# DeltaNet: chain links one place later around the first two merges, a copy moved into the next step, the last step's weights split sooner

**Profiler page.** One profiled execution on the slowest core, in us unless ns is written; L12 is line 12 of the kernel. 1 busy time (PEld: TensorE's weight loads), 2 busy tenths in 40 slices (PEclk: granted clock), 3 DMA queues, 4 the chain that ended last, 5 costly groups with the idle time before them and its releaser, 6 DMA issues.

```text
span 831.0 us, 19772 instructions; the slowest of 8 cores (823.8 to 831.0 us)
## 1 busy us (share of the span) xinstructions
PE 778.4 (94%) x7180; PEld 650.3 (78%) x7180; DVE 587.6 (71%) x950; ACT 471.9 (57%) x824; POOL 46.3 (6%) x64
## 2 busy tenths in 40 slices
PE   4988999999999999998999999999999999799995
PEld 3876788888888888886778899867787987588873
DVE  4447777676868677776666477689858864889877
ACT  4343646455564646465432655586767665666764
POOL 1002020202020010202000000000000000000000
PEclk9998999999999999999999999999999999899998
DMA  8500101010010101021213475456779994699991
GB/s 262 187 27 27 52 28 53 28 53 26 29 51 28 37 18 53 28 79 32 99 54 100 145 255 168 175 198 223 259 235 296 318 347 151 219 288 343 329 339 77
DMA packets 34125, 118.69 MB, mean 143 GB/s; under 512 B 4208, under 2 KB 5616, under 8 KB 34032
## 3 DMA queue, kind: packets, MB, share of 16 engines
q1 hardware_dynamic: 33024, 113.78, 41.5%
q0 software_dynamic: 1008, 3.67, 1.7%
HBM read 116.91 MB, written 0.52 MB: 141 GB/s over the span
## 4 chain that ended last, share of the span: by engine, by line
PE 73%; DVE 9%; DMA 7%; issue 6%; ACT 4%; DVEq 0%; ACTq 0%; SPq 0%
PE PP L233 7%; PE PP L235 7%; PE PP L234 7%; PE PP L254 5%; PE PP L255 5%; PE PP L256 5%; PE DB L878 4%; PE ai_p L233 2%; PE ai_p L235 2%; PE ai_p L234 2%; DVE wlo L228 2%; DMA qT<-in_weights 2%; PE ai_p L254 2%; PE DA L564 2%; PE ai_p L256 2%
## 5 line engine op out<-in xcount | busy, mean ns | idle before, releaser
L228 DVE TENSOR_TENSOR wlo<-raw,whi 128x1024 fp32r<-128x1024 f32 x114 | 136.9, 1221 | 49.2 <-ACT whi L223 47.4
L223 ACT ACTIVATE whi<-raw 128x1024 fp32r<-128x1024 f32 x114 | 117.8, 1055 | 21.9 <-DMA raw<-in_weights 16.1
L233 PE MATMUL PP<-xh,whi 128*128 128x512 f32 (+2 forms) x320 | 125.0, 391 | 1.4 <-ACTq L1295 0.7
L235 PE MATMUL PP<-xh,wlo 128*128 128x512 f32 (+2 forms) x320 | 116.1, 363 | 0.0
L234 PE MATMUL PP<-xl,whi 128*128 128x512 f32 (+2 forms) x320 | 115.9, 362 | 0.0
L254 PE MATMUL PP<-whi,xh 128*128 128x512 f32 x166 | 69.4, 418 | 5.8 <-DVE wlo L228 4.5
L235 PEld LDWEIGHTS PP<-xh,wlo 128*128 128x128 f32 x320 | 60.5, 189 | 10.0
L233 PEld LDWEIGHTS PP<-xh,whi 128*128 128x128 f32 x320 | 60.9, 190 | 8.5 <-issue 1.8
L255 PE MATMUL PP<-wlo,xh 128*128 128x512 f32 x166 | 66.4, 400 | 0.0
L256 PE MATMUL PP<-whi,xl 128*128 128x512 f32 x166 | 66.3, 400 | 0.0
L234 PEld LDWEIGHTS PP<-xl,whi 128*128 128x128 f32 x320 | 61.1, 191 | 6.3
(11 more groups left out here) (414 smaller groups left out, 1800.0 us busy)
## 6 DMA issues: line engine op xcount, KB each, us to landing
raw<-in_weights SPq DMA_DIRECT2D x153, 512.0 KB, 5.2
pr<-in_weights SPq DMA_DIRECT2D x20, 512.0 KB, 10.3
oa<-in_weights SPq DMA_DIRECT2D x10, 512.0 KB, 10.4
qT<-in_weights SPq DMA_DIRECT2D x10, 512.0 KB, 10.2
ga<-in_weights SPq DMA_DIRECT2D x10, 512.0 KB, 10.3
xn<-in_x_frame SPq DMA_DIRECT2D x8, 512.0 KB, 12.4
turned_p<-in_ln_g POOLq DMA_DIRECT2D x3, 512.0 KB, 5.3
turned_p<-in_ln_b POOLq DMA_DIRECT2D x3, 512.0 KB, 6.5
```

The source lines that it names most:

```text
L223: act.activation(split_part(k, u, 0), tiles(k.raw[raw_slot(u)]), ACT.Copy).then_inc(k.w_rounded, 1)
L228: dve.tensor_tensor(split_part(k, u, 1), tiles(k.raw[raw_slot(u)]), split_part(k, u, 0).bitcast(F32), ALU.subtract).then_inc(k.w_split, 1)
L233: pe.matmul(out, w_hi, x_hi, start=first, stop=False)
L235: return pe.matmul(out, w_lo, x_hi, start=False, stop=last)
```

**Starting point.**

| | before |
|---|---|
| median of 3 runs | 833.92 us (833.48 to 835.67) |
| the profiled execution | 832.06 us, span of its slowest core 831.0 us |
| spans of the cores | 823.8 to 831.0 us |
| granted TensorE clock, mean of a core | 0.986 to 0.990 |
| PE (TensorE) busy | 778.4 us, 94% |
| PEld (weight loads, beside PE) | 650.3 us, 78% |
| DVE (VectorE) busy | 587.6 us, 71% |
| ACT (ScalarE) busy | 471.9 us, 57% |
| chain that ended last | PE 73%, DVE 9%, DMA 7%, issue 6%, ACT 4% |

**Computes.**

```python
def unit_lower_inverse(n):          # chunks of 64
    t = jnp.eye(C, dtype=n.dtype) + n
    p = n
    for _ in range(int(math.log2(C)) - 1):
        p = p @ p
        t = t + t @ p
    return t

    kb = k * beta[..., None]
    n = -jnp.einsum('bhncd,bhnsd->bhncs', kb, k) * dec_strict
    t = unit_lower_inverse(n)
    ...
    def step(state, xs):
        u_n, w_n, qk_n, qd_n, kd_n, gt_n = xs
        v_new = u_n - jnp.einsum('bhcd,bhde->bhce', w_n, state)
        o_n = jnp.einsum('bhcd,bhde->bhce', qd_n, state) + jnp.einsum('bhcs,bhse->bhce', qk_n, v_new)
        state = gt_n[..., None, None] * state + jnp.einsum('bhcd,bhce->bhde', kd_n, v_new)
        return state, o_n
```

**Modification.** Three things are moved:

- On TensorE each share around the two merges now stands ahead of its link: v5 comes after the share, s5 after the second product of the first merge, r6 after the next share, v6 after the first product of the second merge, and s6 (link 19) after a share. ScalarE's and VectorE's sides of the links move with them, and ScalarE's SiLU of the keys now stands ahead of v6.
- ScalarE's copy of the second half of the projected values (`copy_proj(act, h, V, 1)`) goes from the end of a step to the next one, behind the exponentials of the query row.
- Unit V_UNITS + 2 is rounded and split at the end of step 6, not in step 7; V_UNITS + 3 is split in round 0 of step 7, not in round 2.

```diff
--- before.py
+++ after.py
@@ -889,9 +889,8 @@
                     last = pe.matmul(HALVES[1][B32[e + 1], c * SUB:(c + 1) * SUB],
                                      ch(nT[b], c)[B32[e], B32[e + 1]], d32[B32[e], c, :], start=True, stop=True)
             last.then_inc(s.u32_done, 1)
+            share()
             link(slot(5, 0))
-            share()
-            link(slot(5, 1))
             pe.wait_ge(s.u32_copied, g + 1)
             for c in range(TT):
                 o = slice(c * SUB, (c + 1) * SUB)
@@ -899,9 +898,9 @@
                     pe.matmul(DC[B32[e], o], u32[B32[e + 1], c, :], pd[B32[e + 1], c, 1, :], start=True, stop=True)
                 last = pe.matmul(DC[B32[1], o], pd[B32[1], c, 1, :], u32[B32[1], c, :], start=True, stop=True)
             last.then_inc(s.x32_done, 1)
+            link(slot(5, 1))
+            share()
             link(slot(6, 0))
-            share()
-            link(slot(6, 1))
 
 
             pe.wait_ge(s.ta_done, g + 1)
@@ -912,8 +911,9 @@
                 last = pe.matmul(HALVES[1][BLOCKS[0], o], nx[BLOCKS[1], c, :], ta[BLOCKS[1], 4 + c, :], start=True, stop=True)
             first.then_inc(s.u64_done, 1)
             last.then_inc(s.u64_done, 1)
+            link(slot(6, 1))
+            share()
             link(19)
-            share()
             pe.wait_ge(s.silu_done, 3 * g + 3)
             pe.wait_ge(k.chain.t_diagonal, 2 * g + 2)
             for c in range(4):
@@ -1048,6 +1048,8 @@
                 o = slice(c * n, (c + 1) * n)
                 last = act.activation(qd[b][:, c, o], DA[:, QROW][:, o], ACT.Exp)
             last.then_inc(s.aq_exp, 1)
+            if g > 0:
+                copy_proj(act, g, V, 1)
             for j in range(2):
                 o = slice(j * HALF, (j + 1) * HALF)
                 act.wait_ge(s.x1_ready, 2 * g + j + 1)
@@ -1062,7 +1064,6 @@
             copy(nx[BLOCKS[1], :, :], tiles(nT[b][:, :])[BLOCKS[0], 4:8, BLOCKS[1]])
             copy_proj(act, h, K, 0)
             if h == HEADS:
-                round_unit(k, act, V_UNITS + 2)
                 round_unit(k, act, V_UNITS + 3)
             for r in range(5):
                 link(slot(r, 0))
@@ -1083,10 +1084,10 @@
             for e in range(2):
                 copy(ta[B32[e], 0:4, B32[e]], d32[B32[e], 0:4, :])
                 copy(ta[B32[2 + e], 4:8, B32[e]], d32[B32[e], 4:8, :])
-            link(slot(5, 0))
             for e in range(4):
                 copy(tiles(nT[b][:, :])[B32[e], :, B32[e]], pd[B32[e], :, 1, :])
-            link(slot(5, 1))
+                if e == 1:
+                    link(slot(5, 0))
             act.wait_ge(s.x32_done, g + 1)
             corner = tiles(DC[:, 0:2 * P], SUB)
             copy(ta[B32[1], 0:4, B32[0]], corner[B32[1], 0:4, :])
@@ -1094,11 +1095,10 @@
             copy(tiles(nT[b][:, :])[B32[0], :, B32[1]], corner[B32[0], :, :]).then_inc(k.chain.t_diagonal, 1)
             act.wait_ge(k.chain.t_diagonal, 2 * g + 2)
             copy(nx[BLOCKS[0], :, :], tiles(nT[b][:, :])[BLOCKS[1], 4:8, BLOCKS[1]])
-            link(slot(6, 0))
             if h < HEADS:
                 round_unit(k, act, 3 * h + 4)
+            silu(act, h, K)
             link(slot(6, 1))
-            silu(act, h, K)
             act.wait_ge(s.u64_done, 2 * g + 1)
             copy(u64[BLOCKS[1], 0:4, :], tiles(HALVES[0][BLOCKS[1], 0:2 * P], CHUNK)).then_inc(s.u64_copied, 1)
             act.wait_ge(s.x64_done, 2 * g + 1)
@@ -1115,7 +1115,8 @@
             act_rows(act, h)
             if h < HEADS:
                 round_unit(k, act, 3 * h + 5)
-            copy_proj(act, h, V, 1)
+            if h == HEADS - 1:
+                round_unit(k, act, V_UNITS + 2)
 
         def dve_keys(dve, h, j):
 
@@ -1201,8 +1202,8 @@
                     conv(dve, h, K, (r - 3,))
                 if r == 3 and h < HEADS:
                     rest_unit(k, dve, unit(h, V))
-                if h == HEADS and r in (0, 2):
-                    rest_unit(k, dve, V_UNITS + 2 + r // 2)
+                if h == HEADS and r == 0:
+                    rest_unit(k, dve, V_UNITS + 3)
                 if h == HEADS and r in LATE_SPLITS:
                     rest_unit(k, dve, V_UNITS + SPLIT_SLOTS + LATE_SPLITS.index(r))
                 link(slot(r, 1))
@@ -1210,16 +1211,14 @@
             for e in (1, 3):
                 last = dve.tensor_copy(u32[B32[e], :, :], tiles(HALVES[1][B32[e], 0:2 * P], SUB))
             last.then_inc(s.u32_copied, 1)
-            link(slot(5, 0))
             conv(dve, h, K, (2,))
-            link(slot(5, 1))
             dve.wait_ge(s.x32_done, g + 1)
             dve.wait_ge(s.d_turned, g + 1)
             dve.tensor_copy(tiles(nT[b][:, :])[B32[2], :, B32[3]],
                             tiles(DC[B32[2], 0:2 * P], SUB)).then_inc(k.chain.t_diagonal, 1)
+            link(slot(5, 1))
+            conv(dve, h, K, (3,))
             link(slot(6, 0))
-            conv(dve, h, K, (3,))
-            link(slot(6, 1))
             if h < HEADS:
                 rest_unit(k, dve, 3 * h + 4)
             dve.wait_ge(s.u64_done, 2 * g + 2)
@@ -1244,6 +1243,8 @@
             dve_rows(dve, h)
             if h < HEADS:
                 rest_unit(k, dve, 3 * h + 5)
+            if h == HEADS - 1:
+                rest_unit(k, dve, V_UNITS + 2)
 
         def pool_keys(pool, h):
```

**Forecast.** TensorE was taken to set the DeltaNet stage's pace, with only small stops in its order to win. Copy 3 us, links 1.5 us and last step's weights 2.5 us sum to 7 us: 827.0 us predicted, between 822.5 and 831.5 us.

**Outcome.** The edit hardly moved the run time (-0.43%).

| | before | after |
|---|---|---|
| median of 5 runs | 833.92 us (832.92 to 835.67) | 830.23 us (829.06 to 831.97) |
| ratio, 95% interval | | 0.9957 (0.9943 to 0.9971) |
| the profiled execution | 832.06 us | 829.06 us |
| spans of the cores | 823.8 to 831.0 us, mean 826.8 | 820.8 to 828.0 us, mean 825.3 |
| chain that ended last | PE 73%, DVE 9%, DMA 7%, issue 6% | PE 83%, DVE 6%, ACT 4%, issue 4%, DMA 2% |

The slowest core, which is the kernel's time, is 3.7 us faster in the median; the mean of the cores' spans in the profiled executions fell by 1.5 us.

A forecast was written before the change was run, and what follows sets the result against it.

The forecast's parts named there:

- last step's weights: Last DeltaNet step: TensorE's 2.5 us wait for a weight split goes when rounding and rest come a step earlier; 2.5 us gained.
- The copy moved out of the step's start: Step starts: the s link no longer waits for ScalarE's copy, 0.4 to 0.6 us in six of seven steps; about 3 us.
- The links around the merges: Both merges: shares ahead of v5 and r6 cover their waits, less a new stop at r7; net gain about 1.5 us.
- The 0.9 us wait: Around the merges: link r6 waited once for 0.9 us, and a share put in front of it was to help.
- the price of the new stop: At r7, only four transposes after s6: VectorE's update of the state may stop it about 0.2 us a step.
- the gain reaches the end: Stages behind DeltaNet, bound by TensorE and loads that follow freed buffers: nearly all of the 7 us should reach the end.
- The way to the other side: r7's stop grows to 0.5 us in seven steps, the last step's 2.5 us is eaten; ends meet at 834.5 us.

**Why the prediction was right in direction and range, and too high in its sum.**

The forecast was 827.0 us, 6.9 us less than before, in a range of 822.5 to 831.5. It came out at 830.23 us, 3.7 us less: the direction was right, and the sum was nearly twice what was gained. **The main cause of the gain is the last step's weights.** With them moved alone the kernel had a ratio of 0.9954 (0.9929 to 0.9979) to before and the last of the DeltaNet's eight steps fell from 41.7 to 39.6 us; with everything else of the change but them the ratio was 1.0004 and the last step took 42.3 us. In a step, the state of one head goes round a chain of products: an r link multiplies by the state, a v link by the inverse, an s link makes the update; r1 is the r link of chunk 1.

- **The last step's weights, counted at 2.5 us: right in size, but partly by luck.** TensorE waited 2.49 us for VectorE's split of one weight unit. With that split made a step earlier, the wait is gone and the last step went from 41.69 to 39.23 us, 2.46 us. What I did not see is that in the kernel before half of the cores then ran 3.4 us at 1.2 GHz, which cost them about 1.5 us more (42.4 against 40.9 us), and that about 0.8 us of the wait is given back, most visibly at the first s link of that step, whose wait for ScalarE grew from 0.35 to 0.75 us because a rounding took the copy's place. On cores without the low clock the last step fell by 1.7 us, on those with it by 3.2; that the mean of the two is the 2.5 us of the forecast is luck. The Trainium skill, "TensorE: Matmul & The Clock Gate", Part 1, names the two rates, 1.2 GHz for an engine that has been idle and 2.4 GHz for a busy one; the trace agrees, with a granted clock of 0.5 behind the 2.49 us wait on cores 0, 3, 4 and 6, while cores 1, 2, 5 and 7 kept 1.0 behind the same wait.

- **The copy moved out of the step's start, counted at 3 us: mis-sized threefold.** ScalarE's copy stood ahead of the first s link of each step. I took the whole stop ahead of that link, 0.4 to 0.6 us, as gained. The stop did go, 3.5 us in six steps on core 4. But the r link behind it needs the state that VectorE copies from that product, and VectorE does a weight unit's split and four tiles of other work first; its own wait appeared and r links took 1.9 us back. With the copy alone the steps were 0.16 us shorter each, not 0.5, about 1 us in six steps, and the last step was 0.7 us longer, since seven of eight cores got the low clock there. The ratio was 1.0003.

- **The links around the merges, counted at 1.5 us: worth nothing.** Two things failed. The 0.9 us wait that I took for link r6, and counted as a gain, is no stop of r6:

```profile
404.63 0.46 PE L555 MATMUL DA<-K,dn_kbg 128*128 128x128 f32 x2 [0.91 <-DVE K L618]
```

In the timeline of before (core 3) that is r4 in the rounds of the last step, a link which the change does not move; ahead of r6 the matmul stood 0.04 us and its weight load 0.12 us a step. The other thing was the price of the new stop. I had named it (link r7 behind s6 with only four transposes between) and put it at 0.2 us a step. It measured 0.40 us in a middle step and 0.76 in step 1, about as much as the stops of the loads ahead of v5 (0.40 us) and r6 (0.12 us) had cost. With the links alone the v links lost 2.4 us of stops in six steps, the r links gained 3.0 us, and the ratio was 1.0 (0.9981 to 1.002). That this stop is the cause was shown by moving r7 behind the merge's last products in the whole change: the DeltaNet then took 353.6 us, against 355.9 with the change and 359.0 before.

- **That the gain reaches the end: nearly right.** The change itself, run again on a chip where all cores had a clock of 0.99, turned the DeltaNet's 3.1 us into 2.6 us in the mean of the cores' spans. In the first run of the change only 1.5 us were seen, while the second die was at 0.976 to 0.979. I have no run of the kernel before under that clock, so how much it took is open. The kernel's time is that of its slowest core, and it fell by 3.7 us, more than either mean; that excess is not explained.

- **The way to the other side** (r7's stop at 0.5 us a step, and a last step that gains nothing) was half true: the stop came out near that, the last step gained in full.

**What to carry to other kernels.**

When work is put between two links of a dependence chain, the time is moved from one gap to the next: count every gap of the chain (here v to s through ScalarE, s to r through VectorE, 1.06 us from start to start) before and after, and call only the difference a gain. A row that says "engine waits 2.6 us for X" prices what goes away and not what comes behind it; ask what the consumer after next waits for, and whether its producer's program order lets it deliver earlier. And before a row of waits is counted as a gain, find its instructions in the timeline: one wait in such a row can belong to a link that the change does not touch. In this kernel the single long stop was worth more than the many short ones: one wait of 2.49 us could be removed, and with it a stretch of slow clock.

**What the runs showed of the hardware.**

- The same wait of TensorE, 2.49 to 2.50 us, went with half the granted clock for 3.4 us on some cores and not on others, in the same execution: the last step took 42.4 to 42.5 us on four cores and 40.9 to 41.0 us on four. How many had it differed from kernel to kernel, at the same wait: 4 of 8 before, 3 of 8 with the links alone, 7 of 8 with the copy alone, 5 of 8 with links and copy (there, on three cores, for 6.8 us), and none of 32 with the wait gone. What decides it for a core no run shows.
- A third granted clock, 0.81, showed in stretches of the later stages in the first trace of the change, on cores 4 to 7, with a mean clock of 0.976 to 0.979, and once, for 15 us, on cores 2 and 3. In the trace of the same kernel run again it did not, and these cores were at 0.989 to 0.991. The Trainium skill, "TensorE: Matmul & The Clock Gate", Part 1, tells of a peak-current limit that takes a die to 13/16 of its clock once a third core of it runs dense matmuls, and holds it there while the load lasts. The measured 0.81 agrees with that figure. The condition does not agree: on the pages of all eight traces TensorE is busy 94 to 95% of the span, with all 8 cores at work, and seven of the eight traces show no stretch at 0.81.
- A round of the state from TensorE through VectorE and back took 1.06 us from start to start, with 0.35 us of VectorE's own work in it.
